# Attention weights kept in SBUF, modulation rows computed during the expert sum, per-gather slots and the final norm in the last sum

## What was changed

Six things change together. The query weights are loaded into `a_wA` once, and the output weights once into memory of `mod` (slots 3 and 4), `g2row` and `kept` that is free during attention. The mask matmul reads one column of the identity, broadcast, in place of `sel`, which is gone. The two key/value rows and the three mixing rows of layer 1 (10 halves) are computed in the block of sum 0, one load after the gathers of each of the first 10 tiles; the other three rows of layer 1 (6 halves) get a stage of their own after attention. In both sums each gather has its own slot of 16 and its own semaphore, and VectorE adds it when it is there. The final norm of a tile is computed in sum 1, one tile behind the adds. The casts of expert weights go out in another order of rows and another split over the groups, and the experts of layer 1 wait for the last of them. The code of a stage of modulation rows moves into a class `Rows` with the same instructions.

```diff
+YS = 16
...
@@ -325,7 +352,8 @@
     def cast_experts(e, first, count):
 
         for x in range(first, first + count):
-            e.dma_start(out=ewb[x * 384:(x + 1) * 384, :], in_=ew1_d[x * 384:(x + 1) * 384, :]).then_inc(cast_out.h, cast_out.dma(x))
+            e.dma_start(out=ewb[x * 384:(x + 1) * 384, :].rearrange("(p k) c -> k p c", k=3),
+                        in_=ew1_d[x * 384:(x + 1) * 384, :].rearrange("(p k) c -> k p c", k=3)).then_inc(cast_out.h, cast_out.dma(x))
...
@@ -1036,6 +1064,8 @@
 
 
                     e.wait_ge(dve_ix.h, dve_ix.at((li, "clear")))
+                    if li == 1:
+                        e.wait_ge(cast_out.h, cast_out.at(63))
...
@@ -1197,42 +1227,102 @@
 
     def sum_phase(li):
 
+
+
+        halves = []
+        if li == 0:
+            halves = (half_rows(kv_ada_w_d, kv_ada_b_d, [(4, None), (3, 4)])
+                      + half_rows(ada_w_d[1][:, 0:3 * D], ada_b_d[1:2, 0:3 * D], [(1, None), (0, 2), (2, None)]))
...
-            ybt = [st.enter_context(nc.sbuf_tensor("m%d_ybt%d" % (li, i), [128, 8, D], F32)) for i in range(2)]
+            ov = out_d.rearrange("(t p) d -> p t d", p=128)
+            ybt = st.enter_context(nc.sbuf_tensor("m%d_ybt" % li, [128, YS, D], F32))
+            rows = Rows(st, 1, halves) if li == 0 else None
+            if li == 1:
+                ob = [st.enter_context(nc.sbuf_tensor("f_ob%d" % i, [128, D], F32)) for i in range(2)]
+                last_g = st.enter_context(nc.sbuf_tensor("f_row", [128, D], F32))
...
+                    if li == 0:
+                        rows.sync(e)
+                        return
+                    for t in range(NT):
+                        e.wait_ge(dve_f.h, dve_f.at(t))
+                        e.dma_start(out=ov[:, t, :], in_=ob[t % 2][:]).then_inc(o_out[t % 2].h, o_out[t % 2].dma(t))
+                    for t in (NT - 2, NT - 1):
+                        e.wait_ge(o_out[t % 2].h, o_out[t % 2].at(t))
...
                     last_y = e.to_reg(NB * 128 - 1)
                     for t in range(NT):
+                        for k in range(8):
+                            n = 8 * t + k
+                            if n >= YS:
+                                e.wait_ge(dve_acc.h, dve_acc.at((li, n - YS)))
+                            e.indirect_dma_start(out=ybt[:, n % YS, :], out_offset=None, in_=ybuf,
+                                                 in_offset=IndirectOffsetOnAxis(ap=dst[:, t, k:k + 1].bitcast(U32), axis=0),
+                                                 bounds_check=last_y, oob_is_err=False).then_inc(y_in[n % YS].h, y_in[n % YS].dma((li, n)))
+                        if t < len(halves):
+                            rows.load(e, t)
...
+                    for t in range(NT):
+                        e.wait_ge(dve_acc.h, dve_acc.at((li, 8 * t + 7)))
+                        norm_act(e, "f", t)
...
+                    def result(t):
+                        e.wait_ge(act_rs.h, act_rs.at(("f", t)))
+                        e.reciprocal(out=rs[:, t:t + 1], in_=rs[:, t:t + 1]).then_inc(dv.h, dv.up())
                         if t >= 2:
-                            e.wait_ge(dve_acc.h, dve_acc.at((li, t - 2)))
+                            e.wait_ge(o_out[t % 2].h, o_out[t % 2].at(t - 2))
+                        e.wait_ge(dv.h, dv.n)
+                        e.scalar_tensor_tensor(out=ob[t % 2][:], in0=x_tok[:, t, :], scalar=rs[:, t:t + 1], in1=mod[:, 0, :], op0=ALU.mult,
+                                               op1=ALU.mult).then_inc(dve_f.h, dve_f.tick(t))
+
+                    for t in range(NT):
+                        if li == 0 and t - 2 in rows.folded:
+                            rows.fold(e, t - 2)
+                        e.wait_ge(x_in[t % 4].h, x_in[t % 4].at((li, t)))
                         for k in range(8):
-                            e.indirect_dma_start(out=ybt[t % 2][:, k, :], out_offset=None, in_=ybuf,
-                                                 in_offset=IndirectOffsetOnAxis(ap=dst[:, t, k:k + 1].bitcast(U32), axis=0),
-                                                 bounds_check=last_y, oob_is_err=False).then_inc(y_in[t % 2].h, y_in[t % 2].dma((li, t, k)))
-
-                @block.vector
-                def _(e):
-                    for t in range(NT):
-                        e.wait_ge(x_in[t % 4].h, x_in[t % 4].at((li, t)))
-                        e.wait_ge(y_in[t % 2].h, y_in[t % 2].at((li, t, 7)))
-                        for k in range(8):
-                            e.wait_ge(dv.h, dv.n)
-                            r = e.scalar_tensor_tensor(out=x_tok[:, t, :], in0=ybt[t % 2][:, k, :], scalar=w8[:, t, k:k + 1], in1=x_tok[:, t, :],
-                                                       op0=ALU.mult, op1=ALU.add)
-                            if k < 7:
-                                r.then_inc(dv.h, dv.up())
-                        r.then_inc(dve_acc.h, dve_acc.tick((li, t)))
-                        e.wait_ge(dve_acc.h, dve_acc.at((li, t)))
+                            n = 8 * t + k
+                            e.wait_ge(y_in[n % YS].h, y_in[n % YS].at((li, n)))
+                            e.scalar_tensor_tensor(out=x_tok[:, t, :], in0=ybt[:, n % YS, :], scalar=w8[:, t, k:k + 1], in1=x_tok[:, t, :],
+                                                   op0=ALU.mult, op1=ALU.add).then_inc(dve_acc.h, dve_acc.tick((li, n)))
+                            e.wait_ge(dve_acc.h, dve_acc.at((li, n)))
+                        if li == 1 and t == 0:
+                            e.wait_ge(act_b.h, act_b.at(("final", 1)))
+                        if li == 1 and t:
+                            result(t - 1)
+                    if li == 1:
+                        result(NT - 1)
...
@@ -1326,21 +1416,23 @@
                         e.memset(kmf[:], 0.0).then_inc(dve_g.h, dve_g.tick("kmf0"))
                         e.memset(v1[:, :, 64:65], 1.0).then_inc(dv.h, dv.up())
                         for t in range(NT):
-                            norm_dve(e, "k", t, 0, 1)
+                            norm_dve(e, "k", t, 3, 4)
                         e.wait_ge(act_k.h, act_k.at((NGR - 1, 7)))
                         e.tensor_scalar(out=kmT[:], in0=kmf[:], scalar1=1.0 / 256, scalar2=None, op0=ALU.mult).then_inc(dve_g.h, dve_g.tick("kmT"))
 
-            mods(2, ada_w_d[1], ada_b_d[1:2, :], 6 * D, [(1, None), (0, 2), (2, None), (4, None), (3, 3), (5, None)])
 
             with ExitStack() as st:
                 def sb(name, shape, dt):
                     return st.enter_context(nc.sbuf_tensor(name, shape, dt))
 
                 wA = sb("a_wA", [128, 8, D], BF16)
+
+                half = [mod[:, 3:5, :].rearrange("p a n -> p (a n)").bitcast(BF16).rearrange("p (k n) -> p k n", k=8),
+                        g2row[:].bitcast(BF16).rearrange("p (k n) -> p k n", k=4), kept[:, 1024:2048].bitcast(BF16).rearrange("p (k n) -> p k n", k=4)]
+                wO = [[half[0][:, kc, :] for kc in range(8)], [half[1 + kc // 4][:, kc % 4, :] for kc in range(8)]]
                 hT = sb("a_hT", [128, KC, TG], BF16)
...
-                sel = [kept[:, 1024 + i * 512:1536 + i * 512].bitcast(BF16).rearrange("p (n j) -> p n j", n=8) for i in range(2)]
...
+                        e.dma_start(out=wA[:], in_=wqv).then_inc(w_in[0].h, w_in[0].dma("q"))
+                        e.dma_start(out=half[0], in_=wov[:, :, 0:512]).then_inc(w_in[1].h, w_in[1].dma(("o", 0)))
+                        e.dma_start(out=half[1], in_=wov[:, 0:4, 512:1024]).then_inc(w_in[2].h, w_in[2].dma(("o", 1)))
+                        e.dma_start(out=half[2], in_=wov[:, 4:8, 512:1024]).then_inc(w_in[3].h, w_in[3].dma(("o", 2)))
                         for G in range(NGR):
-                            for i in range(2):
-                                if G:
-                                    e.wait_ge(pe_o.h, pe_o.at(("a", G - 1, 1, i)))
-                                e.dma_start(out=wA[:, :, i * 512:(i + 1) * 512], in_=wqv[:, :, i * 512:(i + 1) * 512]).then_inc(
-                                    w_in[i].h, w_in[i].dma(("q", G)))
-                            for i in range(2):
-                                e.wait_ge(pe_q.h, pe_q.at((G, i * 4 + 3)))
-                                e.dma_start(out=wA[:, :, i * 512:(i + 1) * 512], in_=wov[:, :, i * 512:(i + 1) * 512]).then_inc(
-                                    w_in[2 + i].h, w_in[2 + i].dma(("o", G)))
-                            cast_experts(e, (14, 17, 21, 26, 32, 40, 48, 56)[G], (3, 4, 5, 6, 8, 8, 8, 8)[G])
+                            if G:
+                                e.wait_ge(pe_o.h, pe_o.at(("a", G - 1, 1, 1)))
+                            cast_experts(e, (14, 18, 23, 29, 37, 46, 55, 62)[G], (4, 5, 6, 8, 9, 9, 7, 2)[G])
...
                             if masked:
-                                e.wait_ge(dve_sel.h, dve_sel.at(("h", G, h)))
+                                n = h * 8 + jt // 2
```

(127 more changed lines are left out.)

47 lines of the change are left out of this document (6 added, 41 removed).

## What the kernel has to compute

```python
for i in range(DEPTH):
    sh1, sc1, g1, sh2, sc2, g2 = ada(c, ada_w[i], ada_b[i], 6)   # silu(c) @ w + b, six rows of 1024
    h = modulate(rmsnorm(x, norm_mix[i]), sh1, sc1)
    if i < N_A_LAYERS:
        y = gmlp_mixer(...)
    else:
        kv = shared_kv(x, c, kv_norm, kv_ada_w, kv_ada_b, kv_w_k, kv_w_v)  # two rows more from c, then k, v, block means of k
        y = moba_mixer(h, b_w_q[j], b_w_o[j], kv[0], kv[1], kv[2])
    x = x + g1 * y
    h = modulate(rmsnorm(x, norm_ffn[i]), sh2, sc2)
    x = x + g2 * moe(h, ...)
return rmsnorm(x, final_norm)

# moba_mixer: q = h @ w_q (16 heads of 64); every query attends to its own block of 256 keys (causal)
# and to the 3 earlier blocks with the largest q . mean(k); the result goes through w_o.
# moe: sum over the 8 chosen experts of weight * swiglu(x), plus a shared expert.
```

## Baseline

| | |
|---|---|
| time before, median of 3 runs | 5502.9 us (5501.88 to 5522.88) |
| profiled execution | 5513.03 us, span of its slowest core 5511.5 us |
| spans of the 8 cores | 5314.9 to 5511.5 us |
| PE busy | 3235.2 us (59%), 18292 matmuls |
| DVE busy | 2001.5 us (36%) |
| ACT busy | 1490.0 us (27%) |
| POOL busy | 1586.6 us (29%) |
| moved by DMA | 877.67 MB, mean 159 GB/s |
| software DMA queue | 612.11 MB, 58.3% of 16 engines' span |

### One profiled run, no edit

How to read it: one execution, slowest core, us unless ns; L and a number is a source line. 1 busy time by engine, 2 the same in 40 slices (tenths; PEclk the granted TensorE clock), 3 DMA queues, 4 the chain that set the end, 5 groups by cost and what they waited for, 6 DMA issues and landing times. The chain is left out here.

```text
span 5511.5 us, 69267 instructions; the slowest of 8 cores (5314.9 to 5511.5 us)
## 1 busy us (share of the span) xinstructions
PE 3235.2 (59%) x18292; PEld 1645.1 (30%) x18292; DVE 2001.5 (36%) x3719; ACT 1490.0 (27%) x2969; POOL 1586.6 (29%) x1622
## 2 busy tenths in 40 slices
PE   3888754566666666620286544567835778777500
PEld 1333322223333332310152323445522333334200
DVE  1233236343222222237320312222275533334366
ACT  1444220111212112200141434456720222223201
POOL 0000000355555555536200000000001333434353
PEclk6778755677777767865576666677856787999855
DMA  8244450587898985268798999998613888885486
GB/s 154 31 62 62 66 101 35 127 201 179 192 202 193 207 189 137 77 226 282 147 134 120 122 123 126 117 112 111 113 50 122 268 276 262 265 276 203 164 302 236
DMA packets 370417, 877.67 MB, mean 159 GB/s; under 512 B 111692, under 2 KB 218828, under 8 KB 358805
## 3 DMA queue, kind: packets, MB, share of 16 engines
q0 software_dynamic: 294176, 612.11, 58.3%
q1 hardware_dynamic: 75894, 261.14, 12.3%
HBM read 1585.13 MB, written 335.54 MB: 348 GB/s over the span
## 5 line engine op out<-in xcount | busy, mean ns | idle before, releaser
L1092 PE MATMUL ps<-m_ring,m_hgT 128*128 x3072 | 914.2, 451 | 85.1 <-ACT m_hgT L1140 73.2
L1114 PE MATMUL ps<-m_ring,m_hidT 128*128 x1536 | 485.9, 448 | 466.4 <-DVE m_hidT L1165 355.5
L1028 POOL DMA_INDIRECT m_ring<-moe_w,kept x576 | 575.9, 1000 | 523.1 <-PE ps L1114 368.8
L1172 DVE TENSOR_TENSOR m_yout<-ps,g2row 128x512 f32<-128x512 f32 x768 | 502.3, 687 | 574.1 <-PE ps L1114 486.2
L1092 PEld LDWEIGHTS ps<-m_ring,m_hgT 128*128 128x128 bf16 x3072 | 338.3, 110 | 616.9 <-issue 525.8
L1148 ACT ACTIVATE m_sg<-ps 128x256 f32<-128x256 f32 x384 | 147.5, 384 | 1380.6 <-PE ps L1092 936.6
L1140 ACT ACTIVATE m_hgT<-ps 128x1024 bf16<-128x1024 bf16 x384 | 393.3, 1024 | 386.2 <-PE ps L1081 177.7
L1158 DVE TENSOR_TENSOR m_hid<-m_sg,ps 128x256 bf16<-128x256 f32 x384 | 161.6, 421 | 898.5 <-ACT m_sg L1148 606.1
L1230 DVE SCALAR_TENSOR_TENSOR x_tok<-m_ybt,kept,x_tok 128x1024 f32<-128x1024 f32 x256 | 328.8, 1284 | 218.0 <-DMA m_ybt<-y_scr,kept 193.5
L1508 ACT ACTIVATE kept<-ps 128x256 bf16<-128x256 f32 (+1 forms) x1152 | 375.3, 377 | 108.0 <-PE ps L1403 56.3
L1219 POOL DMA_INDIRECT m_ybt<-y_scr,kept x256 | 284.9, 1113 | 264.9 <-DVE x_tok L1230 135.0
(11 more groups left out here) (261 smaller groups left out, 4402.5 us busy)
## 6 DMA issues: line engine op xcount, KB each, us to landing
y_scr<-m_yout SPq DMA_DIRECT2D x384, 512.0 KB
w_scr<-moe_w POOLq DMA_DIRECT2D x64, 1536.0 KB, 62.7
wbuf<-ada_w POOLq DMA_DIRECT2D x24, 1024.0 KB, 11.3
g_w<-a_w_in POOLq DMA_DIRECT2D x32, 512.0 KB, 6.4
g_w<-a_w_out POOLq DMA_DIRECT2D x32, 512.0 KB, 5.7
x_scr<-x_tok SPq DMA_DIRECT2D x32, 512.0 KB, 2.9
x_tok<-x_scr SPq DMA_DIRECT2D x32, 512.0 KB
a_wA<-b_w_q POOLq DMA_DIRECT2D x16, 1024.0 KB, 30.7
```

Source lines behind the costliest of these rows:

```text
L1028: e.indirect_dma_start(out=ring[:, s * SLOT + i * 2048:s * SLOT + (i + 1) * 2048], out_offset=None, in_=ew_d[i], in_offset=IndirectOffsetO ...
L1092: r = e.matmul(ps[2 + b % 2][:, :], lhsT=hgT[b % 2][:, kc, :], rhs=w, start=kc == 0, stop=kc == KC - 1)
L1114: r = e.matmul(ps[6 + dh][:, :], lhsT=hidT[b % 2][:, f * 128:(f + 1) * 128], rhs=w, start=f == 0, stop=f == 1)
L1172: e.tensor_tensor(out=yout[b % 2][:, dh * 512:(dh + 1) * 512], in0=ps[6 + dh][:, :], in1=row(5, dh * 512, (dh + 1) * 512), op=ALU.mult).th ...
```

## Expected

From the first sum on, stages follow each other behind barriers, so each saving or addition moves the end. The terms 95 + 100 + 52 - 40 = 207 us take 5502.9 to 5296 us, with 8 chances in 10 between 5225 and 5380.

## On the chip

The kernel now needs 3.6% less time.

The changed kernel takes 5322.6 us (median of 4 runs, 5288.72 to 5439.09) beside 5509.3 us before (4 runs); the ratio is 0.9636, with a 95% interval of 0.956 to 0.9712. It is faster by 187 us. The profiled execution took 5288.72 us, the span of its slowest core is 5286.8 us.

What follows compares the result with a forecast made beforehand.

Steps and rivals of the forecast that it cites:

- Attention: Attention: query weights load once, leaving only the first group's wait of TensorE's 122.6 us; 95 us saved.
- the selector: Mask matmul in attention: same count and shape, nothing counted for the broadcast operand.
- set no end: Casts of expert weights: the missing reload frees DMA for them, but they set no end; no time counted.
- The modulation rows: Modulation rows' stages before and after attention: key/value stage goes, layer 1's stage is halved; 48 + 52 = 100 us saved.
- the key/value stage: Separate stage of 4 halves for the key/value modulation rows: it goes, about 48 us saved.
- the halved stage of layer 1: Layer 1's modulation rows: 12 halves, about 112 us, shrink to 6 after attention, about 60 us; 52 us saved.
- Sum 0: First sum: ten halves of 9 us bring about 260 us to about 300 with DMA engines full; 40 us added.
- Sum 1 and the final norm: Last sum and final norm: single gather slots let DMA run nearly full; 250 us in place of 302, 52 us saved.
- The fear that the broadcast column would load more slowly: Attention's 704 mask matmuls: slower, exposed loads at 0.3 us each lose 211 us; with sum 0's loads, about 5527 us.

Runs made afterwards that it cites:

- run 279: Not a follow-up run: the words say that the 704 mask matmuls take 279 ns on average after the change, 305 ns before.

## Review

### Why the prediction was right, and where it was wrong

It was right in sign and size: 5296 us were forecast with a range of 5225 to 5380 us, 5322.6 us were measured. It was not right step by step: two errors of opposite sign largely cancelled, attention's gain too small by 168 us and a stretch of 106 us that was put at nothing. That is luck.

The main cause of the gain is attention, 263 us shorter (963 to 700 us), and its largest part is that TensorE no longer waits for weights. With contiguous casts, and query and output weights loaded again in each group, attention took 1010 in place of 804 us; in the kernel before those waits were 120.6 us on core 6. Of the 263 us, 104 us came with the casts' new order of rows (804 to 700 us) and 27 us with the wait that the mask matmul lost, each put back by itself; the remaining 132 us are the missing reload as the kernel before had it, by subtraction. The 104 us were lost again behind attention, so for the whole kernel the order of rows was worth nothing (2855 us with the old one, 2858 us with the new one, from the first gather of the first sum to the end).

- Attention was put at 95 us saved, from the 122.6 us that TensorE waited for query weights. The mechanism was right. The term was mis-sized: the reload alone gave 132 us, and it is only part of what attention lost. The loop of scores had stood still 14 to 21 times a core for 2 to 6 us, 54 to 85 us in all, because TensorE's instructions came in behind casts (the DMAs that turn expert weights to bfloat16 in DRAM) in packets of 32 KB; the casts' new order of rows cut them into 4 KB. With contiguous casts put back in the changed kernel, attention took 804 in place of 700 us. And the mask matmul lost one of two waits: put back, it spread score matmuls from 0.28 to 0.36 us and cost 27 us of attention. The prediction saw the selector only as a question of how fast a broadcast column loads.
- That the casts "set no end" is the step that failed. GpSimd stood still for 766.6 us issuing casts, held attention's closing barrier 108 us past attention's last addition, and the stretch to the experts grew from 246 to 408 us. With contiguous casts it is 302 us, the three modulation rows included, but attention is then longer and hides more of them: the last cast had landed 743 us after attention's first load, which is more than the 700 us that attention takes with row-wise ones (800 us there).
- The modulation rows were put at 100 us saved, 48 for the key/value stage and 52 for the halved stage of layer 1. Of the first, 38 us came: from the last addition of sum 0 to the key weights 0.8 us pass in place of 39. Of the second, the three rows left for later cost 302 - 246 = 56 us (60 forecast). But the stretch in front of attention fell only from 324 to 241 us, 83 in place of 112. The six rows themselves had taken 101 us (median of four cores), not 112; and the barrier after keys and values waits for GpSimd's drain of 14 casts, 57 us before already and 78 us with row-wise casts. With contiguous casts the stretch is 223 us, with only 10 of them queued early 178 us.
- Sum 0 was put at 40 us longer by DMA time: 262 and 267 us before, 298 and 306 us after in medians of dies, and a DMA share of 1.00. This held.
- Sum 1 and the final norm were put at 52 us saved, 302 to 250 us. Measured: 310 to 260 us. This held, at a DMA share of 0.94.
- The fear that the broadcast column would load more slowly did not come true: its weight loads take 0.10 us like any other, and the 704 mask matmuls run 279 ns on average after, 305 ns before.

The terms of the prediction make 207 us, and from the first gather on the change is worth 254 us on cores with like clocks. On the slowest core of each profiled execution it is 3109 - 2858 = 251 us, of which layer 0, with the same code, took 26 us back. That the median moved by 187 us has to do with that stretch, which varies by over 100 us, and with the die that ends last; no run settles that part.

### What to carry to other kernels

A bulk copy between DRAM tensors is not free because no engine waits for its data: look at its packet size and at its number of packets. Here large packets held up TensorE's instructions, and many small ones made the issuing engine stand still, so that every load and barrier behind it on that engine paid. Reckon whether a stage that gets shorter still covers the copies that ran behind it. Count what is queued when a stage closes, too: with four of 14 copies moved out of a stage that could not cover them, its barrier opened 7 us behind the stage's work in place of 54.

### What the runs showed of the hardware

- A TensorE instruction fetch is a 16 KB DMA packet. Behind casts in 32 KB packets (4.2 to 4.7 us each) it made TensorE pause 2 to 7 us; each of the 142 and 135 pauses of over 2 us in two kernels contains the end of one.
- GpSimd issues seven row-wise casts of 1.5 MB, 384 packets of 4 KB and some 1,500 of 4 bytes each, and then stands still for about 100 us, until all of them have landed; an issue takes 1.06 us, and 0.52 us with 48 packets of 32 KB, of which it issued 14 in a row without a pause. The Trainium skill, page "DMA: Bandwidth & Descriptors", section "SWDGE vs HWDGE vs iDMA", has GpSimd write the descriptors into rings kept in SBUF. That a full ring is what holds it is our reading; the pause alone is measured.
- GpSimd's drain at the end of a block lasts until the DMAs that it issued have landed: 218.4 us for 14 contiguous casts, 126.5 us for ten; it ended 1.1 and 2.6 us behind their last packet.
- A wait whose semaphore has long been reached still costs TensorE's instruction stream: one more ahead of a matmul took the spacing from 0.28 to 0.36 us.
